# A one-hot scaled by ScalarE, and gates read straight from the accumulator

## The edit

ScalarE now does the multiplication of the second one-hot: VectorE compares for four tokens at once into a new buffer `mark`, which takes the place of `gate`, and ScalarE writes `mark` times the gate value into `hot` (`hot_gates`). The whole copy of the accumulator to `gate` is gone; `gate_early` reads PSUM, so `gates` waits for `gate_mul` before it writes that bank again. Two semaphores are replaced by VectorE's own counter.

```diff
             def gates(j):
-                pe.wait_ge(hot_ready, j + 1)
+                pe.wait_ge(hot_scaled, j + 1)
                 if j >= 2:
                     pe.wait_ge(gate_copy, j - 1)
+                    pe.wait_ge(gate_mul, j - 1)
...
+            def hot_gates(j):
+                act.wait_ge(hot_ready, j + 1)
+                for t in range(4):
+                    n = 4 * j + t
+                    e = act.activation(hot[:, j % HOT_SETS, 1, t], mark[j % HOT_SETS][:, t], ACT.Copy, scale=rT[:, 2, n:n + 1])
+                e.then_inc(hot_scaled, 1)
+
             def gate_out(j):
                 act.wait_ge(gate_mm, j + 1)
-                if j >= 2:
-                    act.wait_ge(gate_mul, j - 1)
-                act.activation(flat(gate[j % 2]), ps[:, j % 2, :], ACT.Copy)
                 act.activation(W[:, 4 * EARLY:NK, ...], ..., ACT.Copy).then_inc(gate_copy, 1)
...
                     high(4 * g + AHEAD + i)
                     if 0 <= g + 1 - EARLY < MID:
-                        gate_out(4 * (g + 1 - EARLY) + i)
+                        j = 4 * (g + 1 - EARLY) + i
+                        if j == 0:
+                            hot_gates(0)
+                            hot_gates(1)
+                        gate_out(j)
+                        if j + 2 < G_STEPS:
+                            hot_gates(j + 2)
...
             def hots(j):
...
-                for t in range(4):
-                    n = 4 * j + t
-                    e = dve.tensor_scalar(hot[:, j % HOT_SETS, 1, t], iota[:], rT[:, 1, n:n + 1], rT[:, 2, n:n + 1], ALU.is_equal, ALU.mult)
-                e.then_inc(hot_ready, 1)
+                dve.tensor_tensor(mark[j % HOT_SETS][:], over_h(iota[:]), rT[:, 1, 4 * j:4 * j + 4].unsqueeze(2).to_broadcast([P, 4, P]),
+                                  ALU.is_equal).then_inc(hot_ready, 1)
...
             def gate_early(j):
...
-                dve.tensor_tensor(x, x, gate[j % 2][:, :, 0:4 * EARLY], ALU.mult).then_inc(gate_mul, 1)
+                dve.tensor_tensor(x, x, ps[:, j % 2, :].rearrange("p (t e) -> p t e", t=4)[:, :, 0:4 * EARLY], ALU.mult).then_inc(gate_mul, 1)
```

More of the change, by code:

```diff
@@ L276, in block_kernel @@
         gsum = at("gsum", [P, 2, PH], O + 159.5)
-        gate = [at(f"gate{i}", [P, 4, P], O + 152 + 4 * i) for i in range(2)]
+        mark = [at(f"mark{i}", [P, 4, P], O + 152 + 4 * i) for i in range(HOT_SETS)]
         iota = at("iota", [P, P], O + 159.5625)
@@ L297, in block_kernel @@
         dve_self, act_self = sem("dve_self"), sem("act_self")
-        sq_ready, sq_sum, sq_added, rows_mm, rstd_ready, silc_ready, ada_dot, mod_ready = [sem(n) for n in (
-            "sq_ready", "sq_sum", "sq_added", "rows_mm", "rstd_ready", "silc_ready", "ada_dot", "mod_ready")]
+        sq_ready, sq_sum, sq_added, rows_mm, rstd_ready, silc_ready, ada_dot = [sem(n) for n in (
+            "sq_ready", "sq_sum", "sq_added", "rows_mm", "rstd_ready", "silc_ready", "ada_dot")]
         w_hi, w_lo, h_ready, h_hi, h_lo, h_free, kv_mm, kv_copied = [sem(n) for n in (
@@ L325, in block_kernel @@
         gelu_done, at_mm, at_copied, w_done = sem("gelu_done"), sem("at_mm"), sem("at_copied"), sem("w_done")
-        cv_ready, cv_exp, pick_done, pick_mm, rT_done = [sem(n) for n in ("cv_ready", "cv_exp", "pick_done", "pick_mm", "rT_done")]
+        cv_ready, cv_exp, pick_done, pick_mm, hot_scaled = [sem(n) for n in ("cv_ready", "cv_exp", "pick_done", "pick_mm", "hot_scaled")]
         hot_ready, gate_mm, gate_mul, gate_copy = sem("hot_ready"), sem("gate_mm"), sem("gate_mul"), sem("gate_copy")
@@ L1388, in _ @@
             me.wait()
-            dve.scalar_tensor_tensor(amp1[:], mod[:, 8:16], 1.0, G1, ALU.add, ALU.mult).then_inc(mod_ready, 1)
-            dve.wait_ge(mod_ready, 1)
+            me.mark(dve.scalar_tensor_tensor(amp1[:], mod[:, 8:16], 1.0, G1, ALU.add, ALU.mult))
+            me.wait()
             def h_scale(half, k):
@@ L1799, in _ @@
             dve.wait_ge(pick_mm, 1)
-            dve.tensor_copy(rT[:].rearrange("p r n -> p (r n)"), ps[:, 2, 0:3 * P]).then_inc(rT_done, 1)
-            dve.wait_ge(rT_done, 1)
+            me.mark(dve.tensor_copy(rT[:].rearrange("p r n -> p (r n)"), ps[:, 2, 0:3 * P]))
+            me.wait()
             def hots(j):
```

## The computation

```python
s = jnp.einsum('thpd,hpnd->thpn', q, sub_keys.astype(f32))
sv, si = lax.top_k(s, K)                      # K = 16, per head and half
cand = sv[:, :, 0, :, None] + sv[:, :, 1, None, :]
cv, ci = lax.top_k(cand.reshape(PEER_TOKEN_BLOCK, PEER_HEADS, K * K), K)
i1 = jnp.take_along_axis(si[:, :, 0], ci // K, axis=-1)
i2 = jnp.take_along_axis(si[:, :, 1], ci % K, axis=-1)
e = i1 * PEER_N_KEYS + i2
gate = jax.nn.softmax(cv, axis=-1)
act = jax.nn.gelu(jnp.einsum('thkd,td->thk', u_emb[e], xb).astype(f32), approximate=False)
return jnp.einsum('thk,thkd->td', (gate * act).astype(xb.dtype), v_emb[e])
```

## The kernel as it stood

| | us |
|---|---|
| time, median of 3 runs | 923.74 (917.4 to 925.9) |
| profiled execution, its own time | 912.44 |
| its span, slowest core (core 4); all cores | 910.7; 883.0 to 910.7 |
| TensorE busy over the span | 792.8 (87%) |
| VectorE busy | 659.3 (72%) |
| ScalarE busy | 458.7 (50%) |
| GELU of ScalarE (L1309), mean of one | 1.135 |

### Profiler output for the unedited kernel

The page is one execution under the profiler, slowest core; times in us unless marked ns, Lnnn a source line. Parts: engine busy times, 40 slices in busy tenths (PEclk is TensorE's granted clock), DMA queues, the critical chain, the costliest instruction groups (busy, mean ns, idle before and its releaser), DMA issues.

```text
span 910.7 us, 10132 instructions; the slowest of 8 cores (883.0 to 910.7 us)
## 1 busy us (share of the span) xinstructions
PE 792.8 (87%) x3729; PEld 590.5 (65%) x3729; DVE 659.3 (72%) x1113; ACT 458.7 (50%) x705; POOL 66.4 (7%) x42
## 2 busy tenths in 40 slices
PE   7098999989749978979899999888999998999975
PEld 2076687874349974469566666665788886666654
DVE  2897895565846763112999837999989988888875
ACT  4154346441245323033445645655878876776664
POOL 0161000402303310000000000000000000000000
PEclk9589999898969999989989999999999999999988
DMA  8950015857165684991878886555699999999990
GB/s 279 324 180 0 1 54 178 250 138 259 51 159 163 207 259 173 328 353 47 295 291 292 294 298 213 173 175 185 209 327 326 330 321 326 329 328 317 325 343 29
DMA packets 57429, 207.86 MB, mean 228 GB/s; under 512 B 15778, under 2 KB 20514, under 8 KB 39844
## 3 DMA queue, kind: packets, MB, share of 16 engines
q1 hardware_dynamic: 57380, 207.21, 68.5%
HBM read 205.10 MB, written 2.10 MB: 228 GB/s over the span
## 4 chain that ended last, share of the span: by engine, by line
PE 44%; DVE 25%; DMA 22%; ACT 4%; issue 2%; SPq 2%; DVEq 0%; ACTq 0%
DMA raw<-in_v 12%; PE ps L599 8%; PE ps L600 7%; PE ps L601 7%; DMA XH<-in_adaT 6%; PE ps L984 6%; PE ps L653 6%; PE ps L930 3%; DVE low_part L1705 3%; DVE kv L1434 3%; DMA ada<-in_adaT 3%; DVE hot L1811 2%; PE ps L999 2%; PE ps L916 2%; DVE W L1824 1%
## 5 line engine op out<-in xcount | busy, mean ns | idle before, releaser
L1705 DVE TENSOR_TENSOR low_part<-raw,high_part 128x1024 fp32r<-128x1024 f32 x212 | 251.1, 1220 | 74.5 <-ACT high_part L1302 73.0
L1302 ACT ACTIVATE high_part<-raw 128x1024 fp32r<-128x1024 f32 x212 | 217.0, 1060 | 75.3 <-DMA raw<-in_v 47.0
L599 PE MATMUL ps<-high_part,wthl 128*128 128x512 f32 x256 | 104.3, 407 | 14.9 <-DVE low_part L1705 14.1
L600 PE MATMUL ps<-low_part,wthl 128*128 128x512 f32 x256 | 100.9, 394 | 0.0
L601 PE MATMUL ps<-high_part,wthl 128*128 128x512 f32 x256 | 100.5, 393 | 0.0
L984 PE MATMUL ps<-raw,h2T 128*128 128x512 f32 x176 | 87.1, 619 | 0.0
L599 PE MATMUL ps<-high_part,h2hi 128*128 128x512 f32 x168 | 76.9, 458 | 4.5 <-DVE low_part L1705 4.5
L599 PE MATMUL ps<-hhi,whi 128*128 128x512 f32 x128 | 52.5, 410 | 25.8 <-DVE hlo L1404 25.8
L599 PEld LDWEIGHTS ps<-high_part,wthl 128*128 128x128 f32 x256 | 48.4, 189 | 38.4 <-issue 17.8
L601 PE MATMUL ps<-high_part,h2lo 128*128 128x512 f32 x168 | 67.7, 403 | 0.0
L600 PE MATMUL ps<-low_part,h2hi 128*128 128x512 f32 x168 | 67.5, 402 | 0.0
(11 more groups left out here) (306 smaller groups left out, 1360.0 us busy)
## 6 DMA issues: line engine op xcount, KB each, us to landing
raw<-in_u SPq DMA_DIRECT2D x64, 1024.0 KB, 5.8
raw<-in_v SPq DMA_DIRECT2D x64, 1024.0 KB, 26.4
XH<-in_adaT SPq DMA_DIRECT2D x32, 512.0 KB, 5.2
wg<-in_w_own SPq DMA_DIRECT2D x4, 2048.0 KB, 14.7
wq<-in_w_q SPq DMA_DIRECT2D x2, 4096.0 KB, 34.8
ada<-in_adaT SPq DMA_DIRECT2D x3, 2048.0 KB, 20.4
XH<-in_xT SPq DMA_DIRECT2D x2, 2048.0 KB, 13.4
wraw<-in_w_kv SPq DMA_DIRECT2D x4, 1024.0 KB, 16.4
```

Source lines behind the costliest of these rows:

```text
L599: pe.matmul(o, wh, xh, start=start, stop=False)
L600: pe.matmul(o, wh, xl, start=False, stop=False)
L1302: act.activation(high_of(n).rearrange("p a n -> p (a n)"), raw_of(n).rearrange("p a n -> p (a n)"), ACT.Copy).then_inc(part_high, 1)
L1705: dve.tensor_tensor(low_of(i), raw_of(i), high_of(i).bitcast(F32), ALU.subtract).then_inc(low_dve, 1)
```

## Timing with the edit

The kernel now needs 5.0% more time.

| | before | after |
|---|---|---|
| time, median, us | 920.57 | 959.81 |
| ratio, with its 95% interval | | 1.0504 (1.029 to 1.0718) |
| span of the profiled slowest core, us | 910.7 (core 4) | 957.4 (core 2) |
| VectorE busy over the span, us | 659.3 | 646.6 |
| ScalarE busy over the span, us | 458.7 | 484.4 |

The kernel became slower: by 39 us between the medians (959.81 - 920.57), by 5.0% or about 46 us by the ratio. A time is the median of all executions of a kernel, some of which were in a slower state of the chip, while a ratio with an interval compares the undisturbed ones alone, so where the two differ the ratio is the better measure.

A forecast was written before the change was run, and what follows sets the result against it. The prediction took the order of waiting, not VectorE's load, to bound the gate steps: four steps 16.8 to 17.8 us against 12.17, so 37 to 45 us more in eight groups; 40 us expected, giving 963 us, between 942 and 978.

The forecast's parts named there:

- VectorE limits the gate steps: In the gate steps VectorE is the limit, busy for 86.6 of 93 us; four steps take 12.17 us.
- The high part stands behind the scaled one-hots and makes a ring: On ScalarE, `high` stands behind `hot_gates`, which waits for VectorE's `hots`; the low part ahead of the next `hots` waits for `high`.
- The gate matmuls wait for the multiply, the compares for the matmuls: In the gate steps, `gates(j+1)` waits for `gate_early(j-1)`, and `hots(j+3)` for `gates(j+1)`; gate_early 0.72 us, gates 1.16 us.
- The ring of 8.4 us for two steps: Gate-step loop: scaled one-hots 1.6, high 1.07, low 1.14, hots 1.2, gate_early 0.72, gates 1.16, hots 1.28, handovers near 0.2.
- the four scaled one-hots: ScalarE's four added scaled activations in each gate step, starting 0.39 us apart: 1.6 us a step, or 1.1 us if shorter.
- The GELU: In the gate steps, the GELU adds 1.1 us to the 16.7 us of four steps, making 17.8 us.
- the sum: Four gate steps take 17.8 us, or 16.8 with shorter scaled activations, against 12.17: 37 to 45 us more in eight groups.
- What the stage loses reaches the end whole: From 646 us TensorE and DMA are nearly full, so the gate stage's gain or loss should reach the end whole.
- The rival: In the gate steps, work done ahead covers the waits; VectorE's load saves 14 us, giving 910 us; faster by over 1%: 0.07.

## Review

### Why the prediction was right, and where its sum was off

The main cause, shown: the change closed a ring of waits over VectorE, ScalarE and TensorE, and the gate steps went from 12.17 to 16.98 us for four, 37.5 us in all. VectorE's low part of a unit waits for ScalarE's high part, which stands behind the scaled one-hots, which wait for VectorE's compares, which wait for the gate matmuls, which wait for VectorE's multiply behind the last low part. With the same computing instructions, but the high part ahead of the scaled one-hots and four accumulator banks for the gates, the kernel took 908.87 us; as the change has them, 959.81 us. So about 50 us lie in who waits for whom, and not in the amount of work.

- "VectorE limits the gate steps": right. It was busy 86.60 of 93 us there, and its idle time in the stage grew from 9.8 to 58.2 us when the change took work off it.
- "The high part stands behind the scaled one-hots and makes a ring": right. Moving it ahead of them, and in every second round ahead of the GELU too, brought the time from 959.81 to 928.99 us, and the stage from 130.1 to 99.6 us.
- "The gate matmuls wait for the multiply, the compares for the matmuls": right, and stronger than the prediction had it, since this ring can also close by itself, at every step. With the PSUM read alone put into the kernel before, the stage took 111.7 us against 92.6, and the kernel 936.57 against 919.49. The other half alone (scaling on ScalarE, copy of the early gates kept) cost 2.05% (925.9 against 908.59 us).
- The ring of 8.4 us for two steps: it measured 7.94. The mis-sized term is the four scaled one-hots, put at 1.6 us from starts 0.39 us apart in another group of activations. They take 1.28 us, which is (1.28 - 0.39)/3 = 0.30 us apart, and the high part starts 1.19 us after the first of them. The GELU, put at 1.1 us on top, adds 0.87 (a round of 8.81 us against 7.94). With both as measured, four steps are 7.94 + 8.81 = 16.75 us; the sum had 17.8, and 16.8 for shorter scaled activations.
- The term that the sum lacked is TensorE's clock: the average of four steps is 16.98 us and not 16.75. In a round of 8.85 us in place of 7.94 the gate matmuls ran at the slow level, and the compares waited 2.23 us for them instead of 1.31 (rows below).
- The Trainium skill, "ScalarE: Activation LUTs", section "What ACT_TABLE_LOAD costs", says that an activation with immediate scale and bias takes 186 ns and 0.833 ns per element, 93 ns more for each operand given as a column pointer, and that neighbours overlap by about 93 ns. By that one of these is an estimated 386 ns and they start 293 ns apart; the trace agrees, with a median of 386 ns and 0.30 us apart. The activations that the estimate of 0.39 us was taken from have two such operands (median 457 ns) and were the wrong likeness.
- "What the stage loses reaches the end whole": right within the noise. For the changed kernel, the one with the high part moved, the one with four banks, the one with both edits and the one with the scaling alone, the stage changed by +37.5, +7.0, +15.4, -11.9 and +15.5 us, and the ratios make about +46, +13, +20, -8 and +19 us of the time. Each stage figure lies inside the interval of its ratio.
- The rival, 910 us from VectorE's shorter work: its size was right and its condition was not met. About that time (908.87 us) appears once both waits are out of the way. VectorE is then busy 74.86 of 80 us, and a shorter ring of VectorE and ScalarE alone sets the pace: compare, scaled one-hots, late copy, high part, low part, compare, 5.14 us for two steps.
- The forecast of 963 us (942 to 978) against 959.81: 40 us of loss expected, 39 measured between the medians. That this is so close is in part luck. The ratio puts the loss at about 46 us with an interval of 26 to 65, and 37.5 us of it are the gate steps, at the low end of the 37 to 45 that the sum gave.

### What to carry to other kernels

Before work moves from a limiting engine to an idle one, write down for each engine what stands behind the moved instruction in its order, and follow the waits round: a ring costs the sum of its members whatever the loads are. Here a saving of 0.4 us of VectorE's work a step cost 1.2 us a step, and one earlier `high` with two spare banks turned the same instructions into a small gain (ratio 0.9913, 0.9829 to 0.9998). When a ring has been opened, look for the next shorter one before calling the busiest engine the limit: here one was left, and the busy time of TensorE (79.15 of 80 us) hid it. When a consumer begins to read a double-buffered accumulator itself, the producer inherits the consumer's place in its queue; add banks in the same change.

### What the runs showed of the hardware

TensorE lost its full clock in places. From 553 to 646 us its granted clock was 1.00 on every core of the kernel before, and 0.94 on core 2 after. After, TensorE sat idle for about 2 us ahead of the gate matmuls once in two steps (1.87 and 2.10 us, the second in the timeline above at 611.14). Matmuls of two split units, the first at the lower level, the second, nine microseconds on, at the higher:

```profile
603.67 0.63 PE L600 MATMUL ps<-low_part,h2hi 128*128 128x512 f32 x1
...
604.10 0.63 PE L601 MATMUL ps<-high_part,h2lo 128*128 128x512 f32 x1
```

```profile
612.34 0.39 PE L600 MATMUL ps<-low_part,h2hi 128*128 128x512 f32 x1
...
612.57 0.40 PE L601 MATMUL ps<-high_part,h2lo 128*128 128x512 f32 x1
```

They start 0.43 us apart and 0.23 us apart. These are the levels of 1.2 and 2.4 GHz; the Trainium skill, "TensorE: Matmul & The Clock Gate", section "Wait — 56ns, not 53.3ns?", gives 426.7 and 215.7 ns for 512 columns, and the trace agrees on the lower level and is slightly above on the higher.

The slow clock came with the ring through ScalarE's high part. In the gate steps the granted clock was 0.91 to 0.98 on every core of the three kernels that have this ring (changed; four banks; scaling alone), and 0.99 or 1.00 on every core of the others (before; high part moved; both edits; PSUM read alone). It cost little of its own. Where it fell on the eight gate matmuls, they took 2.04 us instead of 1.13 and lengthened the ring:

```profile
644.66 2.04 PE L653 MATMUL ps<-hot 128*128 128x128 f32 x8 [2.76 <-DVE W L1833]
...
646.74 0.69 DVE L1818 TENSOR_TENSOR hot<-iota,rT 128x512 f32<-128x512 f32 x1 [2.23 <-PE ps L653]
```

That round took 8.85 us in place of 7.94. A wait of 2.23 us for the gate matmuls occurs once on core 2, whose stage took 130.1 us, and three times on core 0, whose stage took 133.5 us. So of the 37.5 us on core 2 the slow clock explains about 1.
